# Weight loads of 28 KB a row and a ring of 28 slots in an eight-core encoder step

## The chip, the cores and the metric

The kernel is one launch on all eight cores of one Trainium2 chip. Every core runs the same program on other frames: core 0 the 64 sample frames, cores 1 to 4 the four chunks of 64 frames of the prompt; the other three repeat prompt chunks. No core speaks to another, but each reads all the weights, about 242 MB of float32, from its own copy in HBM. The metric is the device time of the slowest core in microseconds (us).

## The reference

One layer of a streaming encoder over 256 prompt frames and 64 sample frames, model width 2048, everything in float32. Cut to what matters:

```python
n1 = rmsnorm(h, g_mix)
z = n1 @ w_in                       # q 1024, k|v 512, u 1024, g_a 2048, g_b 2048 columns
a = window_attention(q, k, v, hist_k, hist_v, sinks) @ w_branch_a
d = pool_mix(u, hist_u, pos0)       # means over 2/4/8/16 frames, minus the frame
b = (grouped(d, pool_group_w) * pool_scale) @ w_branch_b
h = h + (sigmoid(g_a) * a + sigmoid(g_b) * b) @ w_out
h = h + square(relu(rmsnorm(h, g_mlp) @ w_up)) @ w_down      # 2048 -> 8192 -> 2048
h = h + sigmoid(rmsnorm(h, g_ple) @ w_ple_gate) * rmsnorm(p @ w_ple_proj, g_ple_post)
y = rmsnorm(h, g_final)             # besides: last 128 K and V rows, last 15 pooling rows
```

## The kernel before, in words

A core has 64 frames, so each weight is used for one small product and never again. The host lays all weights into one stream in the order of use (`ORDER`): a *block* is 128 weight rows by 512 (at the end 256 or 128) columns, one column range for each of the 128 partitions. Two blocks of 512 columns, 4 KB a partition and 512 KB in all, make a *slot*; there are 462. In HBM the stream is cut into units of `UNIT` columns a partition; within a unit a partition's columns lie together, so that consecutive partitions are `UNIT` columns apart.

In SBUF the stream runs through one ring, `raw`, of `RING` columns. SyncE (SP) issues the loads of `LOADS` in order (line 305); load n waits until TensorE has used the slots that it overwrites (`freed(n)`, semaphore `used`, one count a slot). Before, a load has 3 slots (12 KB a partition), and the ring holds 27 slots, nine loads; the last loads are of 2 and 1 slots. A load's semaphore is complete only when all of it has landed, and TensorE waits for the load that holds the block it wants (`load_with`).

TensorE (PE) goes slot by slot (`products`): a slot's two blocks are multiplied side by side on halves of the array (lines 388 and 389; each float32 product appears as two rows of the trace), except in panels KV and U, where 128 columns of x are stationary and the two blocks go one after the other (line 373). A finished panel is evacuated by ScalarE (ACT, line 516) to `z`, and a *side job* some slots later turns it back to feature rows with the matrix `pair` (line 460).

The start is what the prediction speaks of. Slots 0 to 3 are the four panels P0 to P3 of `p @ w_ple_proj`, one slot each; slots 4 to 11 are panel Q0, 12 to 19 KV, 20 to 27 Q1. SP issues p and then weights. ACT issues, on a queue of its own, the gains, the two halves of x (the core's 64 frames and the 64 before them), the constants (identity, distances, pooling bands; `con`), and the cache and history rows. `pair` is made from `con` by GpSimd (line 474), and every side job of a panel needs it. The ACT program then goes by slots: evacuate P0, evacuate P1, wait for both halves of x and square them (line 584), copy P0's side result (line 528), evacuate P2, copy P1's, evacuate P3, and so on. TensorE does P0's side job behind slot 1, P1's behind slot 2, P2's behind slot 3, P3's behind slot 4, and each needs its panel evacuated. Q, KV and all gates need x times its gain (line 709).

Of the kernel before, what the change touches and what calls it, by code (L numbers as in the profile page):

```python
# [32 lines left out]
PER_PAIR = KA // NPAIR  # L33
QUAD = 4 * T
PANEL = 512
UNIT = 21504
BIG = 3072
SLOT = 1024

GATE_PANELS = ((0, 512), (512, 512), (1024, 512), (1536, 256), (1792, 128), (1920, 128))  # L40
# [2 lines left out]
Y_PARTS = ((0, 8), (8, 16))  # L43


RING = 27 * SLOT
ACCS = 4
SIDES = 4
ZS = 4
# [21 lines left out]
_at = 0  # L71
# [6 lines left out]
SLOTS = len(BLOCKS)  # L78
COLUMNS = SLOTS * SLOT
UNITS = COLUMNS // UNIT  # L80
assert _at == UNITS * UNIT


LOADS = []
while not LOADS or LOADS[-1][1] < COLUMNS:
    _begin = LOADS[-1][1] if LOADS else 0
    _left = (COLUMNS - _begin) // SLOT
    LOADS.append((_begin, _begin + (BIG if _left > 9 else 2 * SLOT if _left > 5 else SLOT)))


WINDOWS = ()
# [3 lines left out]
def load_with(column):  # L95

    return sum(begin <= column for begin, _ in LOADS) - 1


def gate_of(n):  # L100

    begin, end = LOADS[n]
    window = [w for left, w in WINDOWS if COLUMNS - begin <= left * SLOT]
    return load_with(end - window[-1] * SLOT - 1) if window else None


def freed(n):

    return -(-(LOADS[n][1] - RING) // SLOT)

assert all(LOADS[n - LOAD_SEMS][1] <= freed(n) * SLOT for n in range(LOAD_SEMS, len(LOADS)))
assert all(begin // RING == (end - 1) // RING for begin, end in LOADS)

# [76 lines left out]
def encoder_step(nc, x, p_in, gains_in, consts, cache, hist, weights, y, kv_out, pool_out):  # L192
    ctx = ExitStack()
    with ctx:
        def sb(name, cols, rows=P, on=ctx):
            return on.enter_context(nc.sbuf_tensor(name, [rows, cols], F32))

        def sem(name):
            return ctx.enter_context(nc.semaphore(name))

        raw = sb("raw", RING)

# [16 lines left out]
        p_raw = sb("p_raw", KP * T)  # L219
# [8 lines left out]
        con = sb("con", CONSTS - GAINS)  # L228
# [13 lines left out]
        p_loaded, gain_in, con_in, cache_in, hist_in = (sem(n) for n in ("p_loaded", "gain_loaded", "con_in", "cache_in", "hist_in"))  # L242
# [39 lines left out]
        def landing(n):  # L282

            return raw_in[n % LOAD_SEMS], 16 * (n // LOAD_SEMS + 1)
# [10 lines left out]
        @block.sync  # L295
        def _(sp):
            def load(n):
                begin, end = LOADS[n]
                u, at = divmod(begin, UNIT)
                if freed(n) > 0:  # L300
                    sp.wait_ge(used, freed(n))
                gate = gate_of(n)
                if gate is not None:
                    sp.wait_ge(*landing(gate))
                nc.sync.dma_start(raw[:, begin % RING:begin % RING + end - begin],
                                  weights[u * P:(u + 1) * P, at:at + end - begin]).then_inc(raw_in[n % LOAD_SEMS], 16)

            nc.sync.dma_start(p_raw[:, :], p_in).then_inc(p_loaded, 16)
            load(0)
            load(1)  # L310
            for n in range(2, len(LOADS)):
                load(n)
            for j, (first, end) in enumerate(Y_PARTS):
                sp.wait_ge(y_done, j + 1)
                nc.sync.dma_start(y[:, first * T:end * T], y_sb[:, first * T:end * T]).then_inc(y_out, 16)
            sp.wait_ge(y_out, 16 * len(Y_PARTS))

        @block.tensor
        def _(pe):
            seen = {}  # L320

            def need(s, v):
                if seen.get(id(s), 0) < v:
                    pe.wait_ge(s, v)
                    seen[id(s)] = v

            def stationary(stage, j, k):

                if stage == "P":
                    need(p_loaded, 16)  # L330
                    return p_raw[:, k * T:(k + 1) * T]
                if stage in WIDE:
                    need(x_ready[0], 1)
                    need(x_ready[1], 1)
                    return x_st[:, k * P:(k + 1) * P]
                if stage in ("Q", "GA", "GB"):
                    need(x_ready[0], 1)
                    return x_st[:, k * P + T:(k + 1) * P]
                if stage == "B":
                    need(*taken(("D", k // 4)))  # L340
                    st = d_st
                elif stage == "WA":
                    need(*taken(("O", 0)))
                    st = a_st
                elif stage == "WB":
                    need(*taken(("B", k // 4)))
                    st = b_st
                elif stage == "OUT":
                    need(mixed, k // 4 + 1)
                    st = st_b  # L350
                elif stage == "UP":
                    need(h_gain, k // 4 + 1)
                    st = st_a
                elif stage == "DOWN":
                    need(hid_ready, k // 4 + 1)
                    st = hid
                else:
                    need(h_gain, k // 4 + 5)
                    st = st_b
                return st[:, k * T:(k + 1) * T]  # L360

            def products(slot):
                blocks, i, at = BLOCKS[slot], 0, slot * SLOT
                while i < len(blocks):
# [5 lines left out]
                    need(*landing(load_with(at + (1 + side_by_side) * cols - 1)))  # L370
                    w = raw[:, at % RING:at % RING + cols]
                    if not side_by_side:
# [13 lines left out]
                    first, last = k % depth == 0, k % depth == tiled - 2  # L386
                    w2 = raw[:, at % RING + cols:at % RING + 2 * cols]
                    nc.tensor.matmul(acc[n % ACCS][0:T, col:col + cols], stationary(stage, j, k), w, start=first, stop=last)  # L388
# [105 lines left out]
        def _(act):  # L494
# [22 lines left out]

            def consume(job):
                name, out, (sem_taken, _) = job[0], bank(job), taken(job)
                j = job[1]  # L520
                if name in ("P", "KT", "PT", "O", "GA", "GB", "UP", "GATE"):
# [39 lines left out]
                elif name == "GATE":  # L561
# [5 lines left out]
                    if j == GATES - 1:  # L567
                        nc.scalar.activation(mx[:, 0:1], ones[:, 0:1], ACT.Sqrt)

            nc.scalar.dma_start(gain[:, :], gains_in).then_inc(gain_in, 16)  # L570
            for i in range(2):
                n = KD * T
                nc.scalar.dma_start(xt[:, i * n:(i + 1) * n], x[:, i * n:(i + 1) * n]).then_inc(x_in[i], 16)  # L573
            nc.scalar.dma_start(con[:, :], consts).then_inc(con_in, 16)
            nc.scalar.dma_start(cached[0:T, :], cache).then_inc(cache_in, 16)
            act.wait_ge(zeroed, 1)
            nc.scalar.dma_start(before[T - HROWS:T, :], hist).then_inc(hist_in, 16)
# [12 lines left out]
        def _(dve):  # L590
# [12 lines left out]

            def consume(job):
                name, out, (sem_taken, _) = job[0], bank(job), taken(job)
                j = job[1]
                if name not in ("P", "KT", "PT", "O", "GA", "GB", "UP", "GATE"):
# [236 lines left out]
```

## Time and profile before

| | |
|---|---|
| Median of 3 runs | 737.21 us (736.45 to 739.7) |
| Profiled execution | 737.53 us, of which the slowest core's span is 735.7 us |
| Spans of the eight cores | 732.8 to 735.7 us |
| TensorE busy in the span | 556.9 us (76%) |
| ScalarE, VectorE, GpSimd busy | 71.0, 67.3, 9.4 us |
| Bytes by DMA | 245.06 MB, mean 333 GB/s |
| TensorE clock granted, core 0 | 0.941 of full speed |

Spans start at the core's first instruction; about 1.8 us of the device time lie outside of it. Engine rows tell what an engine did; what it waited for is in the waits and in the chain. "DMA" is the mean busy share of the core's 16 DMA engines, and GB/s what they moved, so a stretch in which no transfer was at hand shows as a low share.

### The profile page before, as it was taken

Reading aid. Unit: us, or ns where it says so; the run is one execution under the profiler, and the core shown is the slowest. Engines: PE = TensorE matmul, PEld = TensorE weight load, DVE = VectorE, ACT = ScalarE, POOL = GpSimd, SP = SyncE. Lnnn points to the kernel's source line nnn. Section 1 sums busy time; section 2 is a strip of 40 time slices with the busy share of each in tenths; the row PEclk is TensorE's granted clock in tenths of the full one; section 3 lists DMA queues with packets and bytes.
Section 4 is the critical chain, followed back from the end, with each engine's and each line's share of the span. In section 5 each row is a group of like instructions: output and inputs, shape, how many; then the busy total and the mean of one; then the engine's idle time right before and its main releaser. Section 6 shows DMA issues by size and latency. Waiting matters only on the chain.

```text
span 735.7 us, 5589 instructions; the slowest of 8 cores (732.8 to 735.7 us)
## 1 busy us (share of the span) xinstructions
PE 556.9 (76%) x2436; PEld 207.0 (28%) x2436; DVE 67.3 (9%) x156; ACT 71.0 (10%) x136; POOL 9.4 (1%) x14
## 2 busy tenths in 40 slices
PE   2599999998897867876767776667666776666876
PEld 0344444433333223222222222221121221211324
DVE  0421200000010112000000000000010000100214
ACT  1221311011010001000000000000000000000102
POOL 0020000000000000000000000000000000000001
PEclk9589999999899999999999999999999799999998
DMA  8999999999999999999999999999999999999993
GB/s 247 334 342 342 327 342 340 344 345 336 341 344 338 336 342 349 339 345 344 340 335 350 343 322 345 345 347 344 343 347 330 339 337 341 340 339 351 338 339 133
DMA packets 24072, 245.06 MB, mean 333 GB/s; under 512 B 2832, under 2 KB 2960, under 8 KB 4464
## 3 DMA queue, kind: packets, MB, share of 16 engines
q1 hardware_dynamic: 23184, 242.82, 96.9%
q10 hardware_dynamic: 864, 1.89, 0.9%
q8 instruction: 19, 0.31, 0.2%
q14 instruction: 5, 0.04, 0.0%
HBM read 243.85 MB, written 0.85 MB: 333 GB/s over the span
## 4 chain that ended last, share of the span: by engine, by line
DMA 70%; PE 28%; DVE 1%; issue 1%; ACT 0%; ACTq 0%; DVEq 0%; POOL 0%
DMA raw<-in_weights 67%; PE acc L388 17%; PE acc L373 6%; PE side L460 3%; DMA con<-in_consts 3%; PE side L438 1%; PE acc L389 0%; PE side L429 0%; ACT att L551 0%; ACT z L516 0%; PE side L444 0%; PE side L453 0%; PE side L411 0%; ACTq L573 0%; DVE att L632 0%
## 5 line engine op out<-in xcount | busy, mean ns | idle before, releaser
L388 PE MATMUL acc<-raw,hid 128*64 128x512 f32 x256 | 132.6, 661 | 59.9 <-DMA raw<-in_weights 59.8
L388 PE MATMUL acc<-raw,st_a 128*64 128x512 f32 x256 | 126.0, 623 | 55.0 <-DMA raw<-in_weights 52.6
L389 PE MATMUL acc<-raw,hid 128*64 128x512 f32 x256 | 132.7, 661 | 0.0
L389 PE MATMUL acc<-raw,st_a 128*64 128x512 f32 x256 | 126.2, 624 | 0.0
L388 PE MATMUL acc<-raw,x_st 128*64 128x512 f32 x160 | 78.5, 630 | 5.6 <-DMA raw<-in_weights 5.6
L389 PE MATMUL acc<-raw,x_st 128*64 128x512 f32 x160 | 78.5, 630 | 0.0
L388 PE MATMUL acc<-raw,st_b 128*64 128x512 f32 (+2 forms) x158 | 63.0, 534 | 19.3 <-DMA raw<-in_weights 19.0
L388 PEld LDWEIGHTS acc<-raw,hid 128*64 128x64 f32 x256 | 34.3, 147 | 153.2 <-DMA raw<-in_weights 93.1
L460 PEld LDWEIGHTS side<-pair,z 128*128 128x128 f32 x416 | 56.3, 209 | 56.0 <-issue 56.0
L460 PE MATMUL side<-pair,z 128*128 128x64 f32 x416 | 62.9, 299 | 10.7 <-POOL pair L474 8.7
L388 PEld LDWEIGHTS acc<-raw,st_a 128*64 128x64 f32 x256 | 31.5, 140 | 134.9 <-DMA raw<-in_weights 73.8
L389 PE MATMUL acc<-raw,st_b 128*64 128x512 f32 (+2 forms) x158 | 63.1, 535 | 0.0
L373 PE MATMUL acc<-raw,x_st 128*128 128x512 f32 x96 | 43.1, 598 | 0.0
L516 ACT ACTIVATE z<-acc,fac 128x512 f32<-128x512 f32 (+2 forms) x32 | 21.1, 660 | 225.5 <-PE acc L389 225.5
L516 ACT ACTIVATE z<-acc 128x512 f32<-128x512 f32 x22 | 13.1, 597 | 278.0 <-PE acc L389 278.0
L388 PEld LDWEIGHTS acc<-raw,st_b 128*64 128x64 f32 x158 | 19.2, 139 | 55.0 <-DMA raw<-in_weights 28.7
L389 PEld LDWEIGHTS acc<-raw,hid 128*64 128x64 f32 x256 | 34.3, 147 | 0.0
L388 PEld LDWEIGHTS acc<-raw,x_st 128*64 128x64 f32 x160 | 20.4, 141 | 45.7 <-issue 35.8
L389 PEld LDWEIGHTS acc<-raw,st_a 128*64 128x64 f32 x256 | 31.5, 140 | 0.0
L373 PEld LDWEIGHTS acc<-raw,x_st 128*128 128x128 f32 x96 | 17.6, 190 | 22.0 <-issue 22.0
L683 DVE TENSOR_TENSOR hid<-act_of 128x256 f32<-128x256 f32 x16 | 6.8, 425 | 185.2 <-ACT act_of L560 185.2
L388 PE MATMUL acc<-raw,b_st 128*64 128x512 f32 x32 | 18.2, 687 | 5.2 <-DMA raw<-in_weights 3.2
(113 smaller groups left out, 267.4 us busy)
## 6 DMA issues: line engine op xcount, KB each, us to landing
raw<-in_weights SPq DMA_DIRECT2D x151, 1536.0 KB, 38.1
raw<-in_weights SPq DMA_DIRECT2D x5, 512.0 KB, 35.0
raw<-in_weights SPq DMA_DIRECT2D x2, 1024.0 KB, 37.2
xt<-in_x ACTq DMA_DIRECT2D x2, 512.0 KB, 15.5
out_y<-sig SPq DMA_DIRECT2D x2, 256.0 KB, 2.1
con<-in_consts ACTq DMA_DIRECT2D x1, 256.0 KB, 23.2
out_kv_out<-kv ACTq DMA_DIRECT2D x1, 256.0 KB, 10.1
cached<-in_cache ACTq DMA_DIRECT2D x1, 128.0 KB, 26.7
```

Of the source, the lines that this page charges most:

```text
L373: mm = nc.tensor.matmul(acc[n % ACCS][:, :], stationary(stage, j, k), w, start=k == 0, stop=k == depth - 1)
L388: nc.tensor.matmul(acc[n % ACCS][0:T, col:col + cols], stationary(stage, j, k), w, start=first, stop=last)
L389: mm = nc.tensor.matmul(acc[n % ACCS][T:P, col:col + cols], stationary(stage, j, k + 1), w2, start=first, stop=last)
L438: mm = nc.tensor.matmul(out[rows, i * KEYS:(i + 1) * KEYS], q[rows, c * T:(c + 1) * T], kt[rows, p * KEYS:(p + 1) * KEYS], start=True, sto ...
L460: mm = nc.tensor.matmul(out[:, c * T:(c + 1) * T], z_of(n)[:, c * P:(c + 1) * P], pair[:, :], start=job != LAST_GATE, stop=True)
L516: nc.scalar.activation(z_of(n)[:, 0:cols], acc[n % ACCS][:, 0:cols], ACT.Copy, scale=scale).then_inc(evacuated, 1)
L683: nc.vector.tensor_tensor(quad(hid, j), of, of, ALU.mult).then_inc(hid_ready, 1)
```

## The change

Units shrink to 7168 columns, and a load takes a whole unit: 7 slots, 28 KB a partition, 3.5 MB that lie in one piece in HBM. The ring has 28 slots, four such loads. The first unit is loaded in pieces of 1, 2 and 4 slots, the last 14 slots in pieces of 4, 3, 3, 2, 1 and 1. p moves from SP's queue to ACT's, and the constants from behind x to right behind p, ahead of the gains and x.

```diff
-UNIT = 21504
-BIG = 3072
+UNIT = 7 * 1024
 SLOT = 1024
...
-RING = 27 * SLOT
+RING = 28 * SLOT
...
+PIECES = {0: 1, 1: 2, 3: 4, -14: 4, -10: 3, -7: 3, -4: 2, -2: 1, -1: 1}
 LOADS = []
 while not LOADS or LOADS[-1][1] < COLUMNS:
     _begin = LOADS[-1][1] if LOADS else 0
-    _left = (COLUMNS - _begin) // SLOT
-    LOADS.append((_begin, _begin + (BIG if _left > 9 else 2 * SLOT if _left > 5 else SLOT)))
+    _at = _begin // SLOT
+    LOADS.append((_begin, _begin + PIECES.get(_at if _at < 7 else _at - SLOTS, 7) * SLOT))
...
-            nc.sync.dma_start(p_raw[:, :], p_in).then_inc(p_loaded, 16)
-            load(0)
-            load(1)
-            for n in range(2, len(LOADS)):
+            for n in range(len(LOADS)):
                 load(n)
...
+            nc.scalar.dma_start(p_raw[:, :], p_in).then_inc(p_loaded, 16)
+            nc.scalar.dma_start(con[:, :], consts).then_inc(con_in, 16)
             nc.scalar.dma_start(gain[:, :], gains_in).then_inc(gain_in, 16)
             for i in range(2):
                 n = KD * T
                 nc.scalar.dma_start(xt[:, i * n:(i + 1) * n], x[:, i * n:(i + 1) * n]).then_inc(x_in[i], 16)
-            nc.scalar.dma_start(con[:, :], consts).then_inc(con_in, 16)
```

SP's program, all of it, before: what follows "waits" is a semaphore, 128x3072 the partitions and columns of a load.

```order
L295 UNCONDITIONAL_BRANCH [waits barrier_Pool_Activation_PE_DVE_SP_release]
L308 DMA p_raw<-in_p_in 128x128
L305 DMA raw<-in_weights 128x3072 x9
L305 DMA raw<-in_weights 128x3072 [waits used] x142
L305 DMA raw<-in_weights 128x2048 [waits used] x2
L305 DMA raw<-in_weights 128x1024 [waits used] x5
L315 DMA out_y<-sig 128x512 [waits y_done] x2
L194 UNCONDITIONAL_BRANCH [waits y_out]
```

And now:

```order
L295 UNCONDITIONAL_BRANCH [waits barrier_Pool_Activation_PE_DVE_SP_release]
L305 DMA raw<-in_weights 128x1024
L305 DMA raw<-in_weights 128x2048
L305 DMA raw<-in_weights 128x4096
L305 DMA raw<-in_weights 128x7168 x3
L305 DMA raw<-in_weights 128x7168 [waits used] x60
L305 DMA raw<-in_weights 128x4096 [waits used]
L305 DMA raw<-in_weights 128x3072 [waits used] x2
L305 DMA raw<-in_weights 128x2048 [waits used]
L305 DMA raw<-in_weights 128x1024 [waits used] x2
L312 DMA out_y<-sig 128x512 [waits y_done] x2
```

Nine loads were issued without a wait and are now six, of 1, 2, 4, 7, 7 and 7 slots; 158 loads became 72.

The start of ACT's program before, from its first DMA to its first copy of a side result:

```order
L570 DMA gain<-in_gains_in 128x104
L573 DMA xt<-in_x 128x1024 x2
L574 DMA con<-in_consts 128x512
L575 DMA cached<-in_cache 64x512
L577 DMA before<-in_hist 16x1024 [waits zeroed]
L516 ACT_TABLE_LOAD
L516 ACTIVATE z<-acc 128x512 [waits used] x2
L584 ACTIVATE att<-xt 128x2048 [waits x_in1,x_in0]
L528 ACTIVATE e<-side 128x256 [waits side_ready]
```

And now:

```order
L567 DMA p_raw<-in_p_in 128x128
L568 DMA con<-in_consts 128x512
L569 DMA gain<-in_gains_in 128x104
L572 DMA xt<-in_x 128x1024 x2
L573 DMA cached<-in_cache 64x512
L575 DMA before<-in_hist 16x1024 [waits zeroed]
L513 ACT_TABLE_LOAD
L513 ACTIVATE z<-acc 128x512 [waits used] x2
L582 ACTIVATE att<-xt 128x2048 [waits x_in1,x_in0]
```

Ahead of x stand now p, the constants and the gains, where only the gains did. What the engine does behind its DMAs keeps its order: two evacuations, then the square that waits for both halves of x.

## Rows read from the trace of the kernel before

**Rows 1.** The page: span, slices, queue of the weights, chain; TensorE's longest wait.

```profile
span 735.7 us, 5589 instructions; the slowest of 8 cores (732.8 to 735.7 us)
...
DMA  8999999999999999999999999999999999999993
GB/s 247 334 342 342 327 342 340 344 345 336 341 344 338 336 342 349 339 345 344 340 335 350 343 322 345 345 347 344 343 347 330 339 337 341 340 339 351 338 339 133
...
q1 hardware_dynamic: 23184, 242.82, 96.9%
...
DMA 70%; PE 28%; DVE 1%; issue 1%; ACT 0%; ACTq 0%; DVEq 0%; POOL 0%
...
PE acc L388 <- DMA raw<-in_weights: 156.7, 102, 13.5
```

**Rows 2.** Windows: length, busy time of each engine, PEclk, DMA share, GB/s.

```profile
0.00:12.00 12.00, 0.00 (x0) 0.00 (x0) 0.17 (x1) 1.28 (x1) 1.15 (x5) 1.00 0.82 176
12.00:20.00 8.00, 3.68 (x8) 0.77 (x8) 1.60 (x2) 1.50 (x3) 0.00 (x0) 1.00 1.02 379
20.00:28.00 8.00, 2.13 (x10) 2.04 (x12) 7.22 (x10) 1.75 (x2) 0.32 (x1) 0.58 1.00 317
28.00:60.00 32.00, 32.00 (x105) 14.82 (x104) 5.28 (x16) 6.06 (x11) 4.25 (x2) 0.79 1.00 340
60.00:700.00 640.00, 494.93 (x2143) 176.64 (x2143) 42.90 (x99) 54.60 (x108) 0.85 (x1) 0.95 1.00 341
712.00:720.00 8.00, 6.20 (x36) 2.83 (x38) 0.00 (x0) 1.06 (x2) 0.00 (x0) 1.00 0.98 331
```

**Rows 3.** DMA issues: count, KB each, median us from issue to landing.

```profile
raw<-in_weights SPq DMA_DIRECT2D x151, 1536.0 KB, 38.1
...
xt<-in_x ACTq DMA_DIRECT2D x2, 512.0 KB, 15.5
out_y<-sig SPq DMA_DIRECT2D x2, 256.0 KB, 2.1
con<-in_consts ACTq DMA_DIRECT2D x1, 256.0 KB, 23.2
...
cached<-in_cache ACTq DMA_DIRECT2D x1, 128.0 KB, 26.7
...
before<-in_hist ACTq DMA_DIRECT2D x1, 64.0 KB, 25.8
```

**Rows 4.** Timeline of the first 42 us: start, duration, engine, instruction, idle before.

```profile
14.35 1.23 DVE L709 TENSOR_TENSOR x_st<-xt,gain 128x1024 f32<-128x1024 f32 x1 [13.35 <-DMA xt<-in_x]
...
17.24 0.60 ACT L516 ACTIVATE z<-acc 128x512 f32<-128x512 f32 x1 [1.11 <-PE acc L389]
19.63 1.23 DVE L709 TENSOR_TENSOR x_st<-xt,gain 128x1024 f32<-128x1024 f32 x1 [4.05 <-DMA xt<-in_x]
19.69 1.91 ACT L584 ACTIVATE att<-xt 128x2048 f32<-128x2048 f32 x1 [1.86 <-DMA xt<-in_x]
...
25.41 0.32 POOL L474 TENSOR_TENSOR pair<-con 128x64 f32<-128x64 f32 x1 [23.72 <-DMA con<-in_consts]
...
25.87 1.94 PE L460 MATMUL side<-pair,z 128*128 128x64 f32 x8 [8.68 <-POOL pair L474]
...
27.85 0.38 ACT L528 ACTIVATE e<-side 128x256 f32<-128x256 f32 x1 [6.25 <-PE side L460]
...
33.45 1.97 PE L460 MATMUL side<-pair,z 128*128 128x64 f32 x8
...
41.76 0.59 PE L388 MATMUL acc<-raw,x_st 128*64 128x512 f32 x1
```

**Rows 5.** The chain that ended last, KV's slots 12 to 19 and U0's end: start, us, what.

```profile
47.85 7.06 PE acc L373 x16
55.75 6.92 PE acc L373 x16
...
99.87 3.63 PE acc L373 x8
```

**Rows 6.** Timeline, TensorE's last product of slot 27.

```profile
71.94 0.59 PE L388 MATMUL acc<-raw,x_st 128*64 128x512 f32 x1
```

## The prediction

> **What bounds the kernel now.** I read the page first, then windows, then the DMA issues, then the start as a timeline. The page [rows 1]: the DMA share is 9 in all slices but the first and last, the queue of the weights alone fills 96.9% of sixteen engines' span, 70% of the chain is DMA, and TensorE waits 156.7 us for weights. The windows [rows 2] give the rate: 340 GB/s from 28 to 60 us, 341 over the next 640 us, share 1.00 in both. So the time is bytes over rate, plus a start, plus a tail. Two things can move it: the rate, and any stretch in which no load is at hand. The kernel before has no such stretch; it would show as a low share in the windows.
>
> Bytes arrived by a moment: 176 x 12 + 379 x 8 + 317 x 8 = 7.68 MB at 28 us [rows 2], then 0.341 MB a us. A slot is 0.524 MB, 1.54 us.
>
> **How the two queues share.** This decides the start. ACT's queue moves rows of 4 KB (x) and 2 KB (con), SP's rows of 12 KB. If bytes were shared evenly, 1.36 MB of gains, x and con would be done when as many bytes of weights were. The landings say otherwise [rows 3, 4]. Suppose one row of one queue goes for one row of the other, 8 rows an engine in each load. Then the first half of x lands with load 0 (p 0.066, gains 0.053, 0.524 and 1.573 MB: 2.22 MB, which is 12.3 us by the windows), the second with load 1 (4.31 MB, 17.8 us), con with load 2 (6.15 MB, 23.2 us). VectorE starts on the halves at 14.35 and 19.63 us, and GpSimd on con at 25.41: each 1.8 to 2.2 us later than the mean of the engines, which I read as the slowest engine. The cache rows (four an engine) land about 4 us behind con, the history rows (one an engine) about 1 us behind these: a row for a row.
>
> The Trainium skill, "DMA: Bandwidth & Descriptors", section "Queues, rings and completion order", says that each engine goes round its queues packet by packet, whatever a packet's size. The history rows' 1 us agrees with a packet being one row here.
>
> **The change part by part.**
>
> p, con and gains ahead of x. Row for row they pair with the first three loads, 1, 2 and 4 slots. The halves of x now pair with loads 3 and 4, of 28 KB a row: each 4 KB of x waits for 28 KB of weights. By the end of x the bytes are 0.066 + 0.262 + 0.053 + 1.049 of ACT and 21 slots, 11.01 MB: 12.44 MB. That is 28 + (12.44 - 7.68) / 0.341 = 42.0 us, with the slowest engine 44.0 us, against 19.6. Con lands some 15 us earlier, the first slot perhaps 5 us earlier.
>
> What waits for x. ACT squares x behind the evacuation of P1 and ahead of that of P2, in both kernels. TensorE does slots 0 to 3 and the side jobs of P0 and P1 and stands at P2's. ACT: 44.0 + 1.91 (square) + 0.38 (copy) + 0.60 (evacuation) = 46.9; P2's side job starts at 47.0 instead of 33.45 [rows 4], 13.5 us later. The early constants buy nothing here. All of this would be hidden by the ring if the ring were deep enough; before it was: TensorE is busy all of 28 to 60 us while DMA stays at 1.00 [rows 2].
>
> The clock. Behind TensorE's idle time the granted clock reads 0.58 in 20 to 28 us and 0.79 in 28 to 60 [rows 2]: 0.5, the 1.2 GHz level, up to about 41.5 us and 1.0, the 2.4 GHz level, from there (13.5 x 0.5 + 18.5 = 0.79 x 32). It rose some 15.7 us into the continuous work that begins at 25.87 [rows 4]. P2's side job stood 7.6 us into that work; now it is its beginning, so 7.6 us more go at half speed, 3.8 us lost.
>
> When slots are free. In the trace slot 6 is used at 41.76 + 0.59 = 42.35; slots 12 to 15 take 7.06 from 47.85, so slot 13 ends at 51.4; KV ends at 62.67 and slot 20 at 63.6; slot 27 at 72.5 [rows 4 to 6]. Now: 42.35 + 13.5 + some 0.4 of the lower clock = 56.3; with all 17.3 us, 68.7, 80.9 and 89.8.
>
> When DMA runs dry. Loads 0 to 5 and ACT's transfers are 14.68 + 1.62 = 16.30 MB, done at 28 + 8.62 / 0.341 = 53.3 us. Load 6 needs seven slots, the first seven: issued at 56.3, its bytes flow about 1.5 us later (256 KB of y land 2.1 us after issue [rows 3], of which 0.6 is moving). Idle 4.5 us by the mean of the engines, 2.5 by the slowest. A 7-slot load takes 10.75: load 6 is done at 68.6. Load 7, issued at 68.7, flows at 70.2: 1.6 idle, done at 81.0. Load 8, issued at 80.9, flows at 82.4: 1.4, done at 93.2. Load 9 is issued at 89.8, in time. Loads 11 and 12 lie near the next wide panel, U0, whose end at 103.5 [rows 5] moves to about 119; they cost 0 to 3, and I take 1.5. Sum 9.0 us; ends 5 (engines' skew fills part, the burst of 379 GB/s behind a slow start [rows 2] recurs) and 13 (each panel's wait for ACT also later).
>
> Larger rows and loads, steady state. The unknown is the rate. In 712 to 720 us loads have rows of 8 and 4 KB, and the rate is 331 against 341 with 12 KB [rows 2]; that bounds what size does from there, 3% over a factor of 2 to 3, and in 8 us I trust no 3%. In 12 to 20 us it is 379 with the same 12 KB. So the ends are 331 (21 us more) and 379 (72 us less, of which other waits would eat much), and the nearest row is the 640 us at 341 with 12 KB: I take no change. Waiting for 7 slots at once costs nothing there: TensorE needs about 7 x 0.87 + 1.1 = 7.2 us of each 10.75, and two to three loads stay queued.
>
> The pages point the other way. "HBM Reference" of the Trainium skill, "Specifications (TRN2)", gives a core about 358 GB/s with its neighbour active, and "DMA: Bandwidth & Descriptors", "Rules for kernel authors", asks for 1 MiB or more a DMA; both kernels meet that, and at 358 the time would come down by some 34 us.
>
> Tail. The last landings are again of one slot. The pair of slots ahead of them now comes as one, whose 1.7 us of products fit in the 3 us until the last landing: 0 to 0.5, taken as 0. SP's fewer issues cost nothing.
>
> Sum against the profiled execution: 735.7 + 9.0 + 1.8 outside the span = 746.5; it stands 0.3 above the median of the runs, so 746.
>
> **Rivals.**
> Rate up, faster than before. One 3.5 MB piece of HBM at a time instead of 12 KB out of every 84 KB. For: the 379 GB/s shows that the engines can [rows 2]. Against: 341 in every long stretch, whatever the products did. It decides from 341 x (1 + 9/715) = 345.3 GB/s; at 351 the transfer of some 715 us shrinks by 20: 726.
> Ring not dry. Rows of 28 KB could be split on the way or x be favoured, so that x lands by 34 us or less, or the clock stay up: 1 to 3 us remain of the stalls, 739. For: nothing but that no row above 12 KB stands in the trace. If the change does not do what it says, it is this.
> Rate down, or the stalls longer. 28 KB rows of sixteen engines collide more, or every stall is followed by another through panels U0 and U1: 756.
>
> **How the numbers follow.** Forecast (stalls, same rate) 0.52, with its own range of 741 to 752; ring not dry 0.15; rate up 0.18; worse 0.15. Faster or slower is told from 0.5%, 3.7 us, about what a measurement of this kernel resolves. Faster: the rate case and a little of the second, 0.19. Same: most of the second and part of partial gains, 0.16. Slower: 0.65. Range 731 to 755: it leaves out half of the rate case and the end of the worse one.
>
> **What would show it.** The second half of x starting its VectorE step near 44 us (wrong if below 35); the side job of P2 near 47; TensorE at half clock until about 62; DMA share clearly under 1.00 in 53 to 58 and again near 69 and 81 us; a rate of 341 +- 3 from 130 to 700 us. A rate of 346 or more, or a share of 1.00 from 20 to 100 us, makes the prediction wrong.

## The result and the profile after

The changed kernel takes 744.35 us (median of 6 runs) against 736.88 (6 runs): ratio 1.0085, 95% interval 1.0067 to 1.0103, so it is slower, by about 6 us where the forecast was 9. The profiled execution took 743.76 us with a span of 742.0; before it was 737.53 and 735.7. (Runs in which one die had a clearly lower clock are left out of the ratios; two of the six were such, and the median of the other four is 743.94.)

The page of the changed kernel, lines that answer to [rows 1]; the last two are TensorE's waits for weights and for p (us in all, times, longest):

```profile
span 742.0 us, 5490 instructions; the slowest of 8 cores (738.8 to 742.0 us)
...
DMA  9975999999999999999999999999999999999992
GB/s 272 331 276 211 330 338 325 327 341 349 342 346 344 347 346 346 346 346 349 339 345 347 342 341 349 345 341 346 342 347 344 342 348 347 343 347 343 346 341 114
...
q1 hardware_dynamic: 10656, 242.75, 95.0%
...
DMA 67%; PE 31%; ACT 1%; DVE 1%; issue 0%; ACTq 0%; DVEq 0%
DMA raw<-in_weights 60%; PE acc L385 21%; DMA xt<-in_x 6%; PE acc L370 6%; PE side L457 3%; PE side L435 1%; PE acc L386 0%; PE side L426 0%; ACT att L582 0%; ACT att L548 0%; ACT z L513 0%; PE side L441 0%; PE side L450 0%; PE side L408 0%; ACTq L572 0%
...
PE acc L385 <- DMA raw<-in_weights: 120.1, 46, 4.8
PE acc L385 <- DMA p_raw<-in_p_in: 5.3, 1, 5.3
```

The third and fourth slices carry 276 and 211 GB/s, where nothing like it stood before. The next four read 325 to 338, a mean of 330 where it was 338, and from the ninth on the slices read some 345 where they read 341. The chain has a new member besides, x with 6%. In windows of 4 us on the slowest core (core 5), columns as in [rows 2]:

```profile
48.00:52.00 4.00, 0.00 (x0) 0.00 (x0) 1.76 (x2) 2.48 (x3) 0.00 (x0) 1.00 0.84 284
52.00:56.00 4.00, 3.76 (x12) 2.08 (x12) 4.00 (x3) 1.34 (x4) 0.00 (x0) 1.00 0.04 18
56.00:60.00 4.00, 4.00 (x16) 2.56 (x16) 2.95 (x11) 1.81 (x3) 0.00 (x0) 1.00 0.00 0
60.00:64.00 4.00, 4.00 (x20) 1.31 (x16) 1.94 (x4) 1.12 (x2) 0.00 (x0) 1.00 0.32 100
...
116.00:120.00 4.00, 4.00 (x15) 1.56 (x15) 0.00 (x0) 0.60 (x1) 0.00 (x0) 1.00 0.75 258
```

From 52 to 62 us next to no bytes move: 0.6 + 3.8 + 4.0 + 2.7 = 11 us of DMA time lost in the first four windows. The last line is a smaller loss further on. Why, the timeline of the same core shows (columns as in [rows 4]):

```profile
14.12 0.32 POOL L471 TENSOR_TENSOR pair<-con 128x64 f32<-128x64 f32 x1 [12.43 <-DMA con<-in_consts]
14.58 1.94 PE L457 MATMUL side<-pair,z 128*128 128x64 f32 x8 [3.07 <-POOL pair L471]
...
37.27 1.23 DVE L707 TENSOR_TENSOR x_st<-xt,gain 128x1024 f32<-128x1024 f32 x1 [36.27 <-DMA xt<-in_x]
49.45 1.23 DVE L707 TENSOR_TENSOR x_st<-xt,gain 128x1024 f32<-128x1024 f32 x1 [10.95 <-DMA xt<-in_x]
49.52 1.91 ACT L582 ACTIVATE att<-xt 128x2048 f32<-128x2048 f32 x1 [37.37 <-DMA xt<-in_x]
...
51.60 0.59 ACT L513 ACTIVATE z<-acc 128x512 f32<-128x512 f32 x1
...
52.24 1.97 PE L457 MATMUL side<-pair,z 128*128 128x64 f32 x8 [30.01 <-ACT z L513]
...
54.15 1.12 PE L385 MATMUL acc<-raw,x_st 128*64 128x512 f32 x1
...
59.71 1.04 PE L385 MATMUL acc<-raw,x_st 128*64 128x512 f32 x1
60.57 0.62 PE L385 MATMUL acc<-raw,x_st 128*64 128x512 f32 x1
```

The constants are used at 14.12 us instead of 25.41, the second half of x at 49.45 instead of 19.63. ScalarE has waited 37.37 us for it, and the evacuation of P2 stands behind that wait; TensorE waits 30.01 us for P2's evacuation. Its first seven slots are used only at about 61 us, and load 6 may not be issued before.

For all runs below I use three numbers, each the mean over the eight cores and summed from the DMA packets. The first is DMA time lost from 28 to 135 us: one minus the DMA share, added up over steps of half a microsecond, in which a share above 1 counts as 1 (without that rule each row is 0.3 to 0.6 us less). The second is GB/s from 135 to 700 us, by the packets that ended in that stretch (with packets at its borders counted in part, e3 has 344.2 and e7 341.3, and the others change by 0.1 or less). The third is the time from the last weights' packet to the end of the span.

| kernel | chip | lost 28 to 135 | GB/s 135 to 700 | last packet to end |
|---|---|---|---|---|
| before | a | 0.6 us | 341.6 | 10.2 us |
| changed | b | 8.3 | 344.0 | 12.3 |
| e1 | 4 | 13.2 | 344.9 | 13.1 |
| e2 | 4 | 0.7 | 342.2 | 10.0 |
| e3 | 4 | 1.3 | 344.3 | 12.4 |
| e4 | 4 | 0.7 | 342.8 | 10.1 |
| e5 | 13 | 0.5 | 341.9 | 11.7 |
| e6 | 13 | 4.4 | 342.3 | 11.9 |
| e7 | 13 | 0.4 | 341.6 | 10.5 |
| e8 | 13 | 0.9 | 342.0 | 10.1 |
| c1 (before) | 7 | 0.8 | 341.5 | 10.1 |
| c2 (changed) | 7 | 7.2 | 342.6 | 12.7 |
| c3 | 7 | 0.8 | 340.3 | 10.9 |
| c4 | 7 | 0.9 | 341.5 | 10.0 |

The numbers of chips only say which kernels shared one (a and b: not known whether the same). A rate is compared within a chip alone. Each row is one profiled execution, which need not be a typical one: e5's took 740.00 us, the fastest of its twelve runs with a median of 744.05, and e3's 737.39 with a median of 734.19.

### The profile page after: what moved, and what is told of

It reads as the page before. It is cut to its first block, busy times and chain, and to the rows that moved or that the text cites. A ratio compares the mean times of both kernels' runs of the same rounds, so it can differ in the third digit from the quotient of the medians.

```text
span 742.0 us, 5490 instructions; the slowest of 8 cores (738.8 to 742.0 us)
## 1 busy us (share of the span) xinstructions
PE 574.3 (77%) x2436; PEld 219.7 (30%) x2436; DVE 67.4 (9%) x156; ACT 70.8 (10%) x136; POOL 9.4 (1%) x14
## 4 chain that ended last, share of the span: by engine, by line
DMA 67%; PE 31%; ACT 1%; DVE 1%; issue 0%; ACTq 0%; DVEq 0%
DMA raw<-in_weights 60%; PE acc L385 21%; DMA xt<-in_x 6%; PE acc L370 6%; PE side L457 3%; PE side L435 1%; PE acc L386 0%; PE side L426 0%; ACT att L582 0%; ACT att L548 0%; ACT z L513 0%; PE side L441 0%; PE side L450 0%; PE side L408 0%; ACTq L572 0%
## 5 line engine op out<-in xcount | busy, mean ns | idle before, releaser
L385 PE MATMUL acc<-raw,hid 128*64 128x512 f32 x256 | 138.2, 697 | 51.4 <-DMA raw<-in_weights 51.4
L385 PE MATMUL acc<-raw,st_a 128*64 128x512 f32 x256 | 137.0, 685 | 42.4 <-DMA raw<-in_weights 42.4
L386 PE MATMUL acc<-raw,hid 128*64 128x512 f32 x256 | 138.1, 697 | 0.0
L386 PE MATMUL acc<-raw,st_a 128*64 128x512 f32 x256 | 137.2, 685 | 0.0
L385 PEld LDWEIGHTS acc<-raw,hid 128*64 128x64 f32 x256 | 38.8, 159 | 146.0 <-issue 79.3
L385 PEld LDWEIGHTS acc<-raw,st_a 128*64 128x64 f32 x256 | 36.7, 154 | 125.2 <-issue 78.1
L385 PE MATMUL acc<-raw,st_b 128*64 128x512 f32 (+2 forms) x158 | 61.8, 537 | 15.2 <-DMA raw<-in_weights 15.2
L386 PE MATMUL acc<-raw,st_b 128*64 128x512 f32 (+2 forms) x158 | 61.8, 537 | 0.0
L513 ACT ACTIVATE z<-acc 128x512 f32<-128x512 f32 x22 | 13.2, 598 | 270.5 <-PE acc L386 270.5
L386 PEld LDWEIGHTS acc<-raw,hid 128*64 128x64 f32 x256 | 38.8, 159 | 0.0
L386 PEld LDWEIGHTS acc<-raw,st_a 128*64 128x64 f32 x256 | 36.7, 154 | 0.0
L385 PE MATMUL acc<-raw,a_st 128*64 128x512 f32 x32 | 19.6, 740 | 6.5 <-DMA raw<-in_weights 6.5
## 6 DMA issues: line engine op xcount, KB each, us to landing
raw<-in_weights SPq DMA_DIRECT2D x2, 1536.0 KB, 33.1
```

The costliest lines, as they stand in the source:

```text
L386: mm = nc.tensor.matmul(acc[n % ACCS][T:P, col:col + cols], stationary(stage, j, k + 1), w2, start=first, stop=last)
L513: nc.scalar.activation(z_of(n)[:, 0:cols], acc[n % ACCS][:, 0:cols], ACT.Copy, scale=scale).then_inc(evacuated, 1)
```

## The experiments

### e1_x_first: constants behind x again, rows of 28 KB kept

```diff
-            nc.scalar.dma_start(con[:, :], consts).then_inc(con_in, 16)
             nc.scalar.dma_start(gain[:, :], gains_in).then_inc(gain_in, 16)
...
+            nc.scalar.dma_start(con[:, :], consts).then_inc(con_in, 16)
             nc.scalar.dma_start(cached[0:T, :], cache).then_inc(cache_in, 16)
```

> The changed kernel with one thing undone: the constants go back behind x on ScalarE's queue (p stays ahead). Loads, rows of 28 KB and the ring stay. Theory (row for row, x late): the halves of x pair with loads 1 to 3; the second is complete by 0.07+0.05+1.05 MB and 14 slots, about 8.5 MB, so it lands near 32 us instead of 42 to 49, and con, now behind it, pairs with load 4 and lands near 42 us, so TensorE still cannot do P0's side job before that: most of the stall stays, some 2 us shorter than in the changed kernel in spite of x's earlier landing; 736.9 + 6 - 2 = 741 us. Rival (the stall is x's alone): no DMA share under 1.00 between 28 and 130 us, and with the rate of 344 GB/s the time is 732 us. Rival (the rate of 344 comes from the stalls, which put the cores and engines out of step): the rate falls back to 341 to 342 wherever the stall goes.

Measured: ratio 1.0172 (1.0158 to 1.0185), 747.39 us. Timeline of its slowest core:

```profile
33.63 1.23 DVE L707 TENSOR_TENSOR x_st<-xt,gain 128x1024 f32<-128x1024 f32 x1 [9.94 <-DMA xt<-in_x]
...
44.89 0.32 POOL L471 TENSOR_TENSOR pair<-con 128x64 f32<-128x64 f32 x1 [43.21 <-DMA con<-in_consts]
45.36 1.94 PE L457 MATMUL side<-pair,z 128*128 128x64 f32 x8 [32.64 <-POOL pair L471]
...
52.94 1.97 PE L457 MATMUL side<-pair,z 128*128 128x64 f32 x8
```

The landings are where the rule of a row for a row puts them: x near 33, con near 44 us. So the stall is not x's alone: whichever is last in the queue behind 28 KB rows is late. My size was wrong, and of the wrong sign: the stall was to be some 2 us shorter than in the changed kernel, and the time 741 us. With con late TensorE still has P0's, P1's, P2's and P3's side jobs and slots 2 and 3 before it, and P2's starts at 52.94, later than in the changed kernel; 13.2 us are lost instead of 8.3. Putting the constants first was, beside these loads, the better order.

### e2_con_first_12k: the queues alone changed

The kernel before, with p and the constants ahead on ScalarE's queue as in the change; loads of 12 KB rows, ring of 27 slots.

> The kernel before, with only the queues changed: p, then con, then gains and x on ScalarE's queue, loads of 3 slots with rows of 12 KB and the ring of 27 slots as before. Theory: x pairs with loads 3 and 4 as in the changed kernel, but these are of 12 KB a row: the second half is complete with 0.07+0.26+0.05+1.05 MB and 15 slots, 9.3 MB, near 33 + 2 = 35 us. P2's side job starts near 38 us, 4.5 us later than before, slot 6 is used near 49; DMA has 27 slots and 1.6 MB to move until 52 us and needs three slots free by 49 and six by 54: a stall of 0 to 2 us, rate 341; time 737 to 739 us, same as before or just slower. Rival (the order of the queue is what costs, whatever the rows): the same 6 us as the changed kernel, 743.

Measured: ratio 1.0011 (0.9995 to 1.0026). The second half of x lands 30.2 to 31.6 us after its issue at about 3, so between 33.1 and 34.8 instead of near 20, and 0.7 us of DMA time is lost, as before. The order of the queue costs nothing by itself, and gains nothing.

### e3_small_first_28: small rows only until x is there

```diff
-PIECES = {0: 1, 1: 2, 3: 4, -14: 4, -10: 3, -7: 3, -4: 2, -2: 1, -1: 1}
+PIECES = {0: 1, 1: 2, 3: 4, -14: 4, -10: 3, -7: 3, -4: 2, -2: 1, -1: 1,
+          7: 2, 9: 2, 11: 3, 14: 2, 16: 2, 18: 3, 21: 2, 23: 2, 25: 3}
...
-    LOADS.append((_begin, _begin + PIECES.get(_at if _at < 7 else _at - SLOTS, 7) * SLOT))
+    LOADS.append((_begin, _begin + PIECES.get(_at if _at < 28 else _at - SLOTS, 7) * SLOT))
```

> The changed kernel, constants ahead of x, but slots 7 to 27 are loaded in pieces of 2, 2 and 3 slots (8, 8 and 12 KB a row) instead of 7; from slot 28 on rows of 28 KB as in the changed kernel. Theory (row for row): x's halves pair with loads 3 and 4, of 8 KB a row: complete with 1.43 MB and 11 slots, 7.2 MB, near 27 + 2 = 29 us instead of 42 to 49. P2's side job starts near 32 us, no later than before, so slots 0 to 6 are used by 41 us: no stall, share 1.00 from 28 to 130 us, the rate of 344 stays: 737 - 5 = 732 us. Rival (the coarse loads of 7 slots stall by themselves, because seven slots must be free): stalls near 53 to 60 us stay, 738 or more.

Measured: ratio 0.9998 (0.9976 to 1.0019), 734.19 us where the kernel before took 735.31 on that chip. Timeline, its core 3:

```profile
29.73 1.23 DVE L707 TENSOR_TENSOR x_st<-xt,gain 128x1024 f32<-128x1024 f32 x1 [3.76 <-DMA xt<-in_x]
...
32.52 1.97 PE L457 MATMUL side<-pair,z 128*128 128x64 f32 x8 [11.94 <-ACT z L513]
```

x is there at 29.7, P2's side job starts at 32.52, a microsecond earlier than in the kernel before, and the loss from 28 to 66 us is 0.2 us. Nothing differs from the changed kernel but the pieces of slots 7 to 27, whose rows x has to share with. Load 6 still asks for seven free slots. That shows the cause of the stall; the ring of 28 slots freed by sevens does not stall by itself, but for 2.3 and 3.0 us on two cores in panels U0 and U1 (110 to 135 us). The forecast of 732 was missed. Beside e2, with 12 KB rows on the same chip, the last packet came 2.5 us earlier (720.2 against 722.7 on the average), but 12.4 us passed from there to the end instead of 10.0. The metric takes the slowest core besides: over all runs on that chip the mean of the eight cores' spans is 730.6 us in e3 and 732.1 in the kernel before, while the longest span averages 733.6 and 733.7.

### e4_12k_contiguous and e5_28k_pitch_84k: the row or the layout

e4 is the kernel before with `UNIT = 3 * 1024`, a load in one piece of HBM (the last nine slots as 2, 1, 2, 1, 1, 1, 1); e5 is e3 with `UNIT = 21 * 1024`, rows of 28 KB out of 84.

> The kernel before with units of 3 slots: a load of 3 slots with rows of 12 KB lies in one piece of 1.5 MB in HBM instead of 12 KB out of every 84 KB. Queues, ring, load sizes the same (the last 9 slots as 2,1,2,1,1,1,1). If the one-piece layout is what lifts the rate from 341 to 344 GB/s: 344 here too, 732 us. If the longer row or the larger load is: 341 and 737 us. If it is the desynchronization behind the stalls: 341 and 737 us.

> The kernel of e3 (28 KB rows from slot 28 on, first 28 slots in small pieces) with units of 21 slots: each row of 28 KB is taken out of 84 KB, as the rows of 12 KB were in the kernel before, so only the layout in HBM differs from e3. Read from it: GB/s from 135 to 700 us, which was 341.0 to 342.0 before, 342.5 to 343.4 with 12 KB rows in one piece (e4), 344.0 to 344.7 in e3. If the row's length lifts the rate: 344 as in e3. If the one-piece layout does: 341 to 342. If each gives a part: 343. Time within 0.5% of e3's 734 in any case.

Measured: e4 342.8 GB/s beside e2's 342.2 on its chip, ratio 1.0018 (1.0009 to 1.0027); e5 341.9 beside 341.6 of e7, which has the one-piece layout, on its chip; ratio 1.0061 (1.0037 to 1.0085). In these profiles one piece in HBM is worth some 0.15%, once up and once down. That the layout leaves the time alone is not shown: e5's profile is of its fastest run, its median lies 3.4 us above e7's, and of that the longer end explains 1.2. e5 was to be compared with e3's time, and cannot be: its chip's kernel before took 738.8 us. I then compared rates within a chip only.

### e6_square_late: the wait for x moved

```diff
-                if slot == 1:
+                if slot == 5:
                     for i in range(2):
                         act.wait_ge(x_in[i], 16)
```

> The changed kernel with one thing moved: ScalarE's wait for x and its square stand at slot 5 instead of slot 1, behind the evacuations of P2 and P3. Theory (x is late, and what is queued behind its wait makes it dear): x still lands at 40 to 44 us (46 on the odd core), but TensorE has done P2's and P3's side jobs by then; it starts slot 4 near 44 instead of 47 to 50 and needs only slots 4, 5 and 6 for load 6: 44 + 5.4 = 50 us instead of 56 to 60, before DMA has run out at 53. No stall at 50 to 62 us or under 1 us on most cores, time 738 to 740 us. Rival (the stall comes of the seven slots that must be free at once, through all panels): it only moves on to the next loads, 742 us or more.

Measured: ratio 1.0073 (1.0047 to 1.0098); 1.5 us lost from 28 to 66 us instead of 6.6, but 2.4 from 66 to 110 instead of 0.4. Timeline of its slowest core:

```profile
42.23 22.98 SPq L305 DMA_DIRECT2D raw<-in_weights  x2
...
45.00 1.91 ACT L582 ACTIVATE att<-xt 128x2048 f32<-128x2048 f32 x1 [4.51 <-DMA xt<-in_x]
...
46.95 5.41 DVE L711 TENSOR_REDUCE sums<-att 128x64 f32<-128x1024 f32 x3 [0.78 <-ACT att L582]
...
52.46 0.98 PE L401 MATMUL side<-ones,sums 128*128 128x1 f32 x4 [8.56 <-issue]
```

The first step went as expected: load 6 goes out at 42.23. Then I had overlooked the next reader of x. The side job of x's norm stands behind slot 8 and needs square and sums, 7.4 us of work behind x's landing; TensorE idles 8.56 us ahead of it (the sums end at 52.36, the job starts at 52.46), and load 7 goes out only about 65. The rival was nearer: the stall moves on, and about half of it stays. A late input is cured by landing earlier, not by moving one of its readers.

### e7_fine_tail and e8_fine_84_and_tail: small pieces at the end, then through U0 and U1

e7 is e3 with the last 21 slots as 3, 2, 2, 3, 2, 2, 2, 1, 1, 1, 1, 1; e8 has pieces of 2, 2 and 3 in slots 28 to 83 as well.

> The kernel of e3 with the last 21 slots in pieces of 3, 2, 2, 3, 2, 2, 2, 1, 1, 1, 1, 1 instead of 7, 4, 3, 3, 2, 1, 1. In e3 the last DMA of weights ended at 717.9 to 723.9 us, 3 to 5 us before the kernel before, but 11.2 to 14.5 us passed from there to the end, where it was 9.8 to 10.2 (11.6 on core 6) before. Theory (the tail is TensorE's backlog from large last loads): 9.8 to 11.5 us again, time 731 to 733 us, 0.4% under before. Rival (the backlog is the lower clock, 0.81 to 0.9, of TensorE): the tail stays at 11 to 14 us, 734 us.

> The kernel of e7 with slots 28 to 83 too in pieces of 2, 2 and 3 slots, so that rows of 28 KB begin only behind panel U1. In e3 two cores still lost 2.3 and 3.0 us between 110 and 135 us, in panels U0 and U1, where TensorE needs 1.75 us for a slot and the ring frees seven at a time. Theory: no core loses more than 0.5 us between 28 and 135 us; rate 344 from there; 731 us, 0.5% under before, at or just under e7. Rival (small pieces cost rate while they last): 341 to 342 over 100 us more, no gain on e7.

Measured: e7 1.0016 (0.9998 to 1.0035), e8 1.0005 (0.9988 to 1.0022), beside 1.0061 of e5 on the same chip, which has the large last pieces and the other layout, so that the two ratios do not separate these. From the last packet to the end: 10.5 and 10.1 us against e5's 11.7. Clock 0.86 to 0.89 in e7, no higher than e5's 0.86 to 0.91, so the shorter end comes from the pieces and not from the clock alone. e8 loses no more than 0.2 us in 110 to 135. Neither is faster than the kernel before.

### c1 to c4: four kernels on one chip

c1 is the kernel before, c2 the changed one, c4 is e8 again, and c3 is e8 with pieces of 2, 2 and 3 all the way, so that c3 and c4 differ in slots 84 to 440 only.

> The kernel before as it is, for a trace on the same chip as the next three. Chips differ: the kernel before took 735.3 us on the first chip of these experiments and 738.8 on the second. Ratio 1.000, rate from 135 to 700 us 341 to 342 GB/s, weights' last DMA some 10 us before the end.

> The changed kernel as it is, on the same chip. Theory: lost DMA time 7 to 9 us a core between 28 and 135 us (mean), rate 0.5% above the kernel before's on this chip (minus 3.5 us), 1.5 to 3 us more from the last DMA of weights to the end: ratio 1.0085 again. Rival (the rate of 344 was the chip's, not the rows'): the same rate as the kernel before within 0.1%, and stalls and tail alone make up the difference.

> The kernel with constants ahead of x, units of 7 slots and the ring of 28, but every load behind the first unit of 2 or 3 slots (8, 8 and 12 KB a row); it differs from c4 only in slots 84 to 440. Theory (28 KB rows lift the rate by halving the gaps between packets, and lower TensorE's clock by making it work in bursts): rate here 0.3 to 0.5% under c4's, some 2 to 3 us more time; clock 0.94 to 0.95 where c4 has 0.88. Rival (row size does nothing to the rate): the same rate and time as c4 within 0.1%.

> The kernel of e8 again (28 KB rows only for slots 84 to 440, small pieces elsewhere), on the chip of c1, c2 and c3. Theory: no stall, rate 0.3 to 0.5% over c1's, tail of 10 us: ratio 0.996 to 1.000 to the kernel before. Rival (e8's 1.0005 is its level: the rate gain is not real): ratio 1.000 to 1.001.

Measured: c1 0.9996 (0.9984 to 1.0007), c2 1.0136 (1.0122 to 1.0149), c3 1.0052 (1.0040 to 1.0064), c4 1.0018 (1.0004 to 1.0032). On this chip the change costs 10 us. Mean spans: 743.2 (c2) minus 735.0 (c1) is 8.2. Of it 6.4 us is DMA time lost, 2.6 the longer end, and minus 2.2 the rate (0.3% of some 715 us). The remaining 1.4 is time that the share does not show: from 66 to 110 us, behind the stall, the share is 1.00 in both, but c2 moves 326.8 GB/s where c1 moves 337.5, which over 44 us is 1.4 us of bytes (329.4 against 339.3 in the first pair). Why the bytes come slower there no run shows. The end, windows of c1's slowest core and then c2's:

```profile
715.00:725.00 10.00, 9.52 (x86) 5.73 (x84) 2.44 (x7) 1.82 (x4) 0.85 (x1) 1.00 0.73 261
725.00:735.00 10.00, 4.32 (x46) 3.46 (x42) 5.60 (x19) 2.92 (x7) 1.17 (x3) 0.72 0.13 50
```

```profile
715.00:725.00 10.00, 9.98 (x42) 3.51 (x40) 2.04 (x5) 1.07 (x2) 0.85 (x1) 0.80 0.98 341
725.00:735.00 10.00, 9.98 (x86) 5.96 (x84) 2.17 (x6) 1.82 (x4) 0.85 (x1) 1.00 0.54 199
735.00:745.00 10.00, 4.48 (x54) 3.68 (x50) 5.94 (x20) 2.92 (x7) 1.17 (x3) 0.89 0.11 42
```

In c2 TensorE is busy without a break from 715 to 735, though weights stop before that (share 0.54 in the last of these windows but one): it comes to the end with a backlog. It had waited for seven slots at once, and the granted clock reads 0.80 in 715 to 725; what each of the two gave is not separated here.

The rate is not settled. c4, 28 KB rows for four fifths of the stream and no stall, has c1's rate to the digit (341.5), so on this chip the rows give nothing; c2 has 342.6. On the first chip e3 had 344.3 beside 342.3 and 342.8 with 12 KB rows. c3's shorter rows cost 0.3%, with 4.8 us of DMA time lost from 135 to 700 against 3.6 in c1 and 1.7 in c4. So longer rows do fill the gaps between packets, 1.8 us of them, but the bytes a second hardly follow.

## Why the prediction held, and where it did not

The outcome lay where it was forecast, slower, 744.35 against 746; on another chip the ratio was 1.0136 instead of 1.0085, where 746 stands for 1.012. The path to the stall was right, the sizes behind it in part by luck. Its steps one by one:

- **A row for a row.** Held. In e1, e2 and e3, three other arrangements, the same rule puts x and con within 3.5 us of where they landed. On seven of the eight cores of the changed kernel x's second half landed 39.7 to 41.9 us after its issue, between 42.8 and 45.7 us; forecast 44.0. Con was to be used some 15 us earlier and was by 11.3; the first slot 5, and it was by 8 (5.3 instead of 13.5).
- **The slowest engine 2 us behind the mean.** Failed on core 5, where x landed at 49.4 us, when the core had received about 15.2 MB, though only 12.44 MB stood up to x's end: 2.8 MB, or some 8 us, of lag. On the other seven it was 1.7 to 3.5 us. That core set the span, and in c2 one core, another, did the same (48.9 us); why one lags so is open.
- **ACT's order behind x, P2's side job 2.9 us later.** Held: 49.45 to 52.24 is 2.8.
- **The clock, 3.8 us lost.** Failed. The products come every 0.86 to 0.9 us until 60.57 and then every 0.43. The faster level came 8.3 us behind P2's side job, with which the work restarts, and not 15.7. Over the eight cores it was 8.2 to 10.8 us behind that job, and in the kernel before, where the work restarts two side jobs earlier, 8.1 to 10.8 as well. The column PEclk reads 1.00 in all those windows, and 1.00 too from 28 to 48 us on c1's slowest core, whose products take 0.9 us there. In this stretch it does not tell what the products show, and I had built on it. A window and two products of that core:

```profile
28.00:48.00 20.00, 20.00 (x70) 9.01 (x66) 4.39 (x13) 5.15 (x10) 0.00 (x0) 1.00 1.00 345
...
40.70 1.06 PE L388 MATMUL acc<-raw,x_st 128*64 128x512 f32 x1
41.55 1.06 PE L388 MATMUL acc<-raw,x_st 128*64 128x512 f32 x1
```

- **When DMA runs dry.** The first stall was 6.6 us on the average of the cores and 11.8 on core 5, forecast 4.5. The followers were 1.7 us in all (0.5 in c2), forecast 1.6 + 1.4 + 1.5 = 4.5, and the dips forecast near 69 and 81 us are not there: with no clock penalty the later slots came free in time. On core 5 load 7 went out at 70.35, 9.1 us behind load 6 where 12.4 was forecast, and load 6 landed only at 75.3. 8.3 in the sum where 9.0 stood, by two terms that were mis-sized against each other. The slower bytes from 66 to 110 us, 1.3 us in this pair, stood in no term.
- **Tail 0 to 0.5.** Failed: 2.1 to 2.6 us. I had looked at the last pair of slots, and not at the seven-slot and four-slot loads ahead of them, behind which TensorE has no slack left.
- **The rate unchanged.** In the first pair of profiles it was 344.0 against 341.6, some 5 us, on the same chip 342.6 against 341.5, some 2 us. The figure taken was too low by that. In the first pair lost time, slower bytes behind the stall, tail and rate make 7.7 + 1.3 + 2.1 - 5.0 = 6.1 us where 5.7 lie between the mean spans: the total came near by luck in part, because the misses in tail and rate went in opposite directions.
- **The 358 GB/s.** The Trainium skill, "HBM Reference", section "Specifications (TRN2)", gives a core about 358 GB/s when both cores of a pair stream. The traces do not agree: no core of any run had a mean above 346 from 135 to 700 us.

## What to carry to other kernels

Where two queues take turns row by row, the small transfers' landing time is set by the row length of the stream beside them: lengthen the stream's rows only once the inputs that gate the first compute have landed, and list every reader of such an input (here a square, a norm and a wide panel), since curing one shows the next. In a stream that is at its bandwidth, larger loads have little to give and two things to lose, the ring's slack while compute lags and the short end; keep both ends in small pieces. And compare rates only between kernels that ran on the same chip, after a look at whether the profiled execution is typical of its runs.

## What was unexpected of the hardware

- The same kernel took 735.3, 738.6 and 738.8 us on three chips, more than most differences tested here, and the changed kernel's ratio was 1.0085 once and 1.0136 once.
- TensorE's mean granted clock was 0.94 to 0.96 on the cores of c1, 0.86 to 0.90 in c4 and 0.93 to 0.95 in c3. c3 and c4 differ only in the size of the loads for slots 84 to 440, so the larger loads lower it at equal work; that the longer bursts of work with longer waits between are the reason is likely and not shown. It cost next to nothing while DMA was the bound.
- Rows of 28 KB raised the rate by 0.4 to 0.8% on one chip (e3 and e1 beside e2 and e4), with a stall and without, and by nothing (c4) to 0.3% (c2) beside c1 on another. What makes the difference stays open.
